# A different order for the cache copies among SyncE's transfers in a two-layer decoder step

**Profiler page.** The page is one execution under the profiler, slowest core; times in us unless marked ns, Lnnn a source line. Parts: engine busy times, 40 slices in busy tenths (PEclk is TensorE's granted clock), DMA queues, the critical chain, the costliest instruction groups (busy, mean ns, idle before and its releaser), DMA issues.

```text
span 1272.0 us, 16186 instructions
## 1 busy us (share of the span) xinstructions
PE 1142.9 (90%) x5441; PEld 736.3 (58%) x5442; DVE 428.3 (34%) x843; ACT 224.4 (18%) x508; POOL 225.1 (18%) x484
## 2 busy tenths in 40 slices
PE   5999799999949899974999999999474999999998
PEld 2887688778822688863455455554353455545554
DVE  3356456755820466123111011112733111101113
ACT  1122122122110144111111111111001111111110
POOL 1014212411410122002022222210002022222210
PEclk9999899999957699975899999999665899999999
DMA  9999999999789988899999999999999699999996
GB/s 372 332 380 379 397 387 359 342 398 386 273 291 357 395 263 292 333 364 322 329 431 429 428 398 405 417 392 389 377 335 332 263 390 392 388 390 392 399 423 229
DMA packets 62931, 462.64 MB, mean 364 GB/s; under 512 B 12112, under 2 KB 20192, under 8 KB 47888
## 3 DMA queue, kind: packets, MB, share of 16 engines
q1 hardware_dynamic: 49136, 440.29, 89.5%
q0 software_dynamic: 5536, 18.88, 4.0%
q10 hardware_dynamic: 8232, 3.13, 1.0%
HBM read 455.19 MB, written 183.41 MB: 502 GB/s over the span
## 4 chain that ended last, share of the span: by engine, by line
PE 59%; DVE 7%; issue 3%; DMA 3%; ACT 1%; POOL 1%; ACTq 1%; POOLq 0%; DVEq 0%; SPq 0%
PE bank L1228 17%; PE bank L1214 11%; PE bank L1254 8%; PE bank L1203 5%; PE bank L1165 2%; PE bank L1097 2%; DMA region_a<-in_w_up_dram 2%; PE bank L1124 1%; PE bank L1132 1%; PE bank L1144 1%; PE bank L1175 1%; PE bank L285 1%; PE bank L1260 1%; PE bank L1104 1%; PE bank L1121 1%
## 5 line engine op out<-in xcount | busy, mean ns | idle before, releaser
L1053 PE MATMUL bank<-uT,ring_lo 128*128 128x264 f32 x1152 | 273.9, 392 | 8.5 <-DVE uT L298 6.0
L1053 PEld LDWEIGHTS bank<-uT,ring_lo 128*128 128x128 f32 x1152 | 218.0, 194 | 48.8 <-issue 9.7
L1214 PE MATMUL bank<-scratch 128*128 128x128 f32 (+1 forms) x768 | 149.3, 328 | 18.0 <-POOL scratch L568 18.0
L1214 PEld LDWEIGHTS bank<-scratch 128*128 128x128 f32 (+1 forms) x768 | 113.9, 204 | 50.6 <-POOL scratch L568 18.2
L783 DVE RECIPROCAL scratch<-scratch 128x264 f32<-128x264 f32 x48 | 86.5, 1802 | 112.0 <-ACT scratch L630 112.0
L1228 PE MATMUL bank<-ring_lo,scratch 128*64 128x512 f32 x512 | 117.5, 613 | 0.0
L1254 PE MATMUL bank<-ring_lo,scratch 128*64 128x512 f32 x512 | 113.4, 595 | 0.8 <-issue 0.8
L1228 PE MATMUL bank<-region_a,scratch 128*64 128x512 f32 x512 | 112.6, 592 | 0.9 <-DMA region_a<-in_w_up_dram 0.9
L959 DVE TENSOR_TENSOR scratch<-bank,scratch 128x512 f32<-128x512 f32 x16 | 11.1, 692 | 291.6 <-PE bank L1228 291.6
L553 POOL TENSOR_TENSOR small<-epsc 128x1 f32<-128x1 f32 x83 | 16.0, 195 | 387.4 <-PE bank L1260 334.8
L1228 PEld LDWEIGHTS bank<-region_a,scratch 128*64 128x64 f32 x512 | 37.0, 137 | 73.9 <-issue 73.9
(11 more groups left out here) (220 smaller groups left out, 1206.4 us busy)
## 6 DMA issues: line engine op xcount, KB each, us to landing
out_dram<-in_cache_kv_w_dram SPq DMA_DIRECT2D x128, 1023.5 KB, 18.0
ring_lo<-in_w_gate_dram SPq DMA_DIRECT2D x32, 2048.0 KB, 12.0
region_a<-in_w_up_dram SPq DMA_DIRECT2D x32, 2048.0 KB, 15.2
ring_lo<-in_w_down_dram SPq DMA_DIRECT2D x32, 2048.0 KB, 16.1
ring_lo<-in_w_qkv_dram SPq DMA_DIRECT2D x18, 2048.0 KB, 17.0
out_dram<-in_cache_kv_w_dram SPq DMA_DIRECT2D x32, 1022.0 KB, 33.2
ring_lo<-in_cache_kv_w_dram POOLq DMA_DIRECT2D x24, 512.0 KB, 10.4
ring_lo<-in_cache_kv_w_dram SPq DMA_DIRECT2D x6, 2048.0 KB, 13.8
```

Of the source, the lines that this page charges most:

```text
L1053: last = mm(z_bank[s % 4][:, 0:T], w[:, k, at:at + P], uT[:, k, :], start=(k == 0), stop=(k == KT - 1))
L1214: last = mm(bank[m // 4][:, m % 4 * P:(m % 4 + 1) * P], u_tok[0:sizes[b], b, m * P:(m + 1) * P], pick[0:sizes[b], b, :], start=(b == 0), s ...
```

**Timings so far.**

| | before |
|---|---|
| timed runs, median (lowest to highest) | 1278.0 us (1276.45 to 1280.06) |
| the profiled execution's own time | 1273.8 us |
| its span in the profile | 1272.0 us |
| TensorE busy | 1142.9 us (90%) |
| VectorE busy | 428.3 us (34%) |
| moved by the transfer engines | 462.64 MB, mean 364 GB/s |
| of it by SyncE's queue | 440.29 MB |
| granted TensorE clock, mean | 0.915 |

**Reference program.**

```python
for i in range(2):
    yp, ys = mixer(i, rms_norm(hp), rms_norm(hs))        # 0: attention, 1: pooling
    hp, hs = hp + yp, hs + ys
    hp, hs = moe_ffn(hp, ...), moe_ffn(hs, ...)
# in attn_sample, for each of the windows 128, 512, 2048:
    k_ext = concatenate([buf[:, :, 0], k[:, :, g]], axis=1)
    v_ext = concatenate([buf[:, :, 1], v[:, :, g]], axis=1)
    new_kv.append(stack([k_ext[:, -buf_len:], v_ext[:, -buf_len:]], axis=2))
# in moe_ffn, gates are zero outside the two experts chosen:
    a, c = einsum('td,edf->tef', u, wg), einsum('td,edf->tef', u, wu)
    out = einsum('tef,efd->td', silu(a) * c * gates[:, :, None], wd)
```

**Modification.** Only the order in which SyncE issues changes; the transfers themselves, 168 copies among them, stay the same. `next_pair` now takes copies for each of its six loads. In attention one copy more is issued per four heads, and four pieces more between attention's end and the output projection. The opening of layer 0 then has 16 copies where it had 23, four of them between the two down loads. The last pair load of layer 0 is taken out of the loop, and 21 copies are dealt between and behind its six loads, where 30 copies came behind all of them. Three of the other nine go into the first three rounds of layer 1's loop, and six to the end. The copy `(2, 7, 7)` moves from the last round of layer 0's loop to the end as well, so that 13 copies are issued behind the last loads, where there were six.

```diff
                     bias_load(r * 4 + b, b)
                     move(2, 6, r * 4 + b - 4)
+                move(2, 0, r + 9)
             for n in range(12, 16):
                 move(2, 6, n)
             sp.wait_ge(biased, H)
             expert(1, 1, 0)
+            move(1, 1, 0)
+            move(1, 1, 1)
             sp.wait_ge(qk_staged, PAIRS)
             sp.wait_ge(v_staged, PAIRS)
             expert(0, 0, 1)
+            move(1, 1, 2)
+            move(1, 1, 3)
             expert(1, 1, 1)
             for n in range(PIECES[1]):
-                move(1, 1, n)
+                move(1, 2, n)
             sp.wait_ge(wo_ready, KT)
-            expert(0, 0, 2)
-            expert(1, 1, 2)
-            for n in range(10, 13):
-                move(2, 0, n)
-            for b in range(2, 7):
-                for n in range(PIECES[1]):
-                    move(1, b, n)
+            for odd, batches in ((0, (3,)), (1, (4, 5, 6))):
+                expert(odd, odd, 2)
+                for b in batches:
+                    for n in range(PIECES[1]):
+                        move(1, b, n)
 
             def next_pair(r, rounds, moves):
 
-                sp.wait_ge(gate_done, rounds)
-                for odd in range(2):
-                    expert(r * 2 + odd, odd, 0)
-                sp.wait_ge(up_done, rounds)
-                for odd in range(2):
-                    expert(r * 2 + odd, odd, 1)
-                for move_args in moves:
-                    move(*move_args)
-                sp.wait_ge(y_half, rounds * 2)
-                for odd in range(2):
-                    expert(r * 2 + odd, odd, 2)
+                for what in range(3):
+                    if what == 2:
+                        sp.wait_ge(y_half, rounds * 2)
+                    else:
+                        sp.wait_ge((gate_done, up_done)[what], rounds)
+                    for odd in range(2):
+                        expert(r * 2 + odd, odd, what)
+                        for move_args in moves[2 * what + odd]:
+                            move(*move_args)
...
             sp.wait_ge(rounds_ready, 1)
-            with sp.Fori(1, NP + 1) as p:
-                next_pair(p, rounds_at(0, p), [(2, 7, p - 1)])
-            for b in range(1, 6):
-                for n in range(IN_QKV, 16):
-                    move(2, b, n)
+            with sp.Fori(1, NP) as p:
+                next_pair(p, rounds_at(0, p), ((), (), (), ((2, 7, p - 1),), (), ()))
+            late = [(2, b, n) for b in range(1, 6) for n in range(IN_QKV, 16)]
+            next_pair(NP, rounds_at(0, NP), (late[0:2], late[2:4], late[4:6], late[6:9], late[9:12], late[12:21]))
             sp.wait_ge(rounds_ready, 2)
-            with sp.Fori(1, NP) as p:
-                next_pair(p + NP, rounds_at(1, p), [(2, 7, p + 7)])
+            with sp.Fori(1, 4) as p:
+                next_pair(p + NP, rounds_at(1, p), ((), (), (), ((2, 7, p + 7),), (), ((2, 5, p + 12),)))
+            with sp.Fori(4, NP) as p:
+                next_pair(p + NP, rounds_at(1, p), ((), (), (), ((2, 7, p + 7),), (), ()))
             for n in range(PIECES[1]):
                 move(1, 7, n)
+            for move_args in late[21:27] + [(2, 7, 7)]:
+                move(*move_args)
             move(2, 0, 15)
             move(2, 7, 15)
```

**Predicted.** The prediction took TensorE to bound the kernel where the change acts. Its sum was 1278.0 + 11.5 (the end) - 2 (first layer's opening) = 1287.5, said as 1287 us, between 1279 and 1293; slower 0.80.

**Outcome.** The kernel now needs 6.4% more time.

| | before | after |
|---|---|---|
| timed runs, median | 1277.58 us (four runs) | 1359.72 us (1358.69 to 1360.49) |
| ratio of the times, 95% interval | | 1.064 (1.0621 to 1.0658) |
| span in the profile | 1272.0 us | 1358.7 us |
| TensorE busy | 1142.9 us (90%) | 1147.8 us (84%) |
| granted TensorE clock, mean | 0.915 | 0.889 |

The forecast was 1287 us. TensorE has the same work; of the 86.7 us by which the two profiled spans differ, 81.8 are idle time of TensorE (210.9 against 129.1 us). Three lines of the page after show where: TensorE's busy tenths in 40 slices of the span, those of the transfer engines, and the chain that ended last, by engine.

What follows compares the result with a forecast made beforehand.

Steps and rivals of the forecast that it cites:

- the account of layer 0's opening: First layer's opening: fewer copies ahead of the second pair's up matrices give back TensorE's 0.9 us wait, and little more.
- a term of -2 us: First layer's opening, in the sum: the 0.9 us wait given back, and another 1 us allowed for its growth in timed runs.
- The end: Behind the last loads: seven more copies take about 21 us, idle transfer engines absorb 9.5, and 11.5 us are added.
- The wait for the up matrices: First layer's opening: the second pair's up matrices land 28.0 us after their release; TensorE's 0.9 us loss can be regained.
- Layer 1's opening: Second layer's opening: the queue already runs dry, share 0.46 from 980 to 1000, so draining it earlier gives nothing.
- the copies in attention: Attention: it has room for three copies, and its TensorE work stays as it is.
- The 4.2 us between the timed and the profiled run: Timed 1278.0 against profiled 1273.8: if part is the up-matrix wait grown longer, another 1 us may come back.

**Why the prediction was wrong.**

**The main cause, missed altogether: four copies, moved ahead of the wait for the output projection, hold ScalarE's issues through the first 64 us of layer 0's opening.** The prediction gives those four no term of their own, and looks only at what SyncE's queue does to its own transfers and to TensorE. ScalarE issues small transfers in the same stretch, four with the router's weights and then seven for the pooling mixer; before, with SyncE's queue dry for 8 us, the last of them ended at 545.4, only 2.9 us before the norm's first step, a square on ScalarE, at 548.3. With four copies more the queue did not run dry before the next batch came on top. The two long issues grew from 20.6 to 91.8 us, and the first pair's gather began at 667.5 instead of 593.9: 73.6 of the 86.7 us by which the profiled spans differ (the medians of the timed runs differ by 82.1). It is shown in three ways: with the four copies put back the kernel took 1284.8 us instead of 1359.7; with these four moved alone, in the kernel before, it took 1354.9 against 1273.4; and with SyncE's order left as changed but ScalarE's transfers issued at other places it took 1284.8 against 1272.1.

**The step that failed** is the account of layer 0's opening. The prediction put the change there at a gain and nothing else: the one wait of TensorE, 0.9 us for up matrices, given back, and "little more", in the sum a term of -2 us. It put the cost of the four copies ahead of the wait for the output projection at nothing, without a reason. What stood in its place was a loss of 73.6 us up to the first gather, of which 2.0 came back by the third. The rows used were those of TensorE's waits and the totals of windows; ScalarE's timeline of before, with an issue of 17.10 us where its twin took 0.41, was not among them. There the end of ScalarE's last issue at 545.4 shows a margin of 2.9 us, and the change put about 12 us of copies ahead of it (an estimate: four of some 3 us).

**The end: right in mechanism and nearly in size.** The forecast was that seven more copies of the caches behind the last loads outlast the results by 11.5 us. The stretch from the issue of the output stores to the end grew from 4.8 to 18.1 us, 13.3 us; with only the place of these seven copies different, two kernels differ by 12.0 us (1284.8 and 1272.7). The forecast had 9.5 of the copies' 21 us go into idle time of the transfer engines; by the two kernels some 9 did (an estimate, 21 - 12).

**The wait for the up matrices: given back, and lost again.** A gain of 1 to 2 us was expected in layer 0's opening. From the first gather to the third it took 80.45 us before (593.91 to 674.36) and 78.47 after (667.46 to 745.93), so 2.0 us came back: TensorE's wait of 0.9 us for the up matrices is gone, and with it a pause of 0.8 us ahead of the down products. In layer 1's opening the stretch from the first square to the first gather grew from 88.20 to 89.96 us. The sums of the norm took 5.53 instead of 3.84 us there, at a granted clock of 0.50, that is the lower of its two levels (1.2 GHz), after TensorE had paused for 2.5 us (958.06 to 960.59). Before, a pause of 2.5 us at the same place (886.47 to 889.00) was followed by matmuls at 1.00. Why the clock fell in one and not in the other stays open; the kernel with both groups of copies put back had these sums at 5.51 us too.

**Layer 1's opening and the copies in attention: right.** Draining the queue earlier in layer 1 gave nothing, and with the extra copies in attention the norm's square stood between 2.4 us earlier and 1.2 us later than before in the kernels without a long issue ahead of it (545.91, 547.96 and 549.45 against 548.29), so they cost nothing that can be told from scatter.

**The 4.2 us between the timed and the profiled run** were read, with an if, as a wait that grows in some executions. On the chip of most experiments 13 runs of the same kernel lay between 1270.2 and 1278.0 us, so a difference of that size is within its scatter, and no run ties it to the openings.

**What holds the issues** is bounded by the traces, but not settled. SyncE was itself issuing only until 561, yet ScalarE stayed held until 613.5, so it does not wait for SyncE's issuing. Nor do the copies have to drain first: with the four copies moved alone, the third router transfer (1024 short runs by the code) was issued in 69.7 us, and that ended at 587.2 while the transfer engines still moved 337 GB/s; with the router's transfers issued early, five later ones of 120 or 128 rows took 6.9 to 9.0 us each while 285 to 514 GB/s moved. Both come to some 57 to 70 ns per run (an estimate: 69.70/1024, 6.86/120, 8.97/128), against 3.4 ns in the gap of the kernel before (3.46/1024). The pace is not fixed: where the pooling transfers came behind the router's exponentials, two issues of 128 rows took 11.8 and 14.6 us. In every kernel here two transfers went in at once (0.4 to 0.7 us each) ahead of the first that was held. The Trainium skill, in "Perfetto Trace Analysis", section "DMA Instruction — HWDGE (DVE, Sync)", says that such an instruction's interval covers the wait for the lock and the generation of descriptors but not the movement of data. On the movement the trace agrees: in the kernel with the router's transfers early, a transfer of 1024 KB was issued in 0.39 us and landed 42.9 us after its issue. Whether the long issues are lock or generation no run here shows. In "DMA: Bandwidth & Descriptors", section "Queues, rings and completion order", the Trainium skill says that each transfer engine takes turns between its queues packet by packet. The issues that got through under full copies would fit that; no run here shows the turns themselves. Whether the limit is room for descriptors in ScalarE's own queue was not tried.

**What to carry to other kernels.**

Where two engines issue transfers, look at the durations of the issues themselves on the engine that also computes: an issue of 17 us beside a twin of 0.4 us is a warning, and the time between the last issue's end and the engine's next use is the margin that more bulk transfers may eat. A pause in a bulk queue can be what lets the small transfers of another queue through, so filling it isn't free even where the bandwidth is there: four copies in such a pause cost 81 us here. Put the small transfers of a computing engine where that engine is idle anyway. And issue as few bulk copies as possible behind the last loads: those loads can only be issued late, so every copy behind them is late too.

**What the runs showed that was not expected.**

- Where four copies of 1 MB stand decides over 75 to 81 us: behind the wait for the output projection they cost nothing that can be measured, and ahead of it they cost that much (1359.7 - 1284.8 in two sets of runs, 1354.9 - 1273.4 on one chip).
- Under full copies the issues did not stop, they slowed: some 57 to 70 ns per run of a transfer in two kernels, against 3.4 ns with SyncE's queue dry. By that, a transfer of 1024 short runs is the costly one to issue, however few its bytes: 64 KB took 62.8 us to issue in the kernel after, and 1024 KB took 0.39 us where it was the first of its series.
- With the pooling transfers issued behind the router's exponentials, four issues that took 29.7 us cost TensorE a wait of 0.2 us: the kernel took 12.7 us more than the one before, which the end's 12 us account for.
